# Attention loop in groups of eight heads with token tiles alternating, bias and maximum in one vector operation

## Chip, cores and metric

One core of one Trainium2 chip. The metric is device time in microseconds of the whole kernel; the kernel before has a median of 1612.12 us over 3 runs (1607.48 to 1612.37).

## Reference

A trunk of two layers over one sequence of 256 tokens, model width 1024, float32. Layer 0 is a gated recurrence with a dense feed-forward part; layer 1 is an attention with a mixture of 8 experts. The change lies in the attention:

```python
def nsa_attention(xn, w_q, w_o, rel_bias, k_cmp, v_cmp, k_slc, v_slc, k_win, v_win):
    q = proj[..., :N_HEADS * Dh].reshape(B, S, G, R, Dh) * (Dh ** -0.5)     # 16 heads in 2 groups, Dh = 64
    gates = jax.nn.sigmoid(proj[..., N_HEADS * Dh:].reshape(B, S, 3, G, R))
    ...
    o_cmp = jnp.einsum('bgrsc,bcgd->bsgrd', p_c.astype(dt), v_cmp)          # 15 compressed keys
    ...
        s_s = jnp.einsum('bqgrd,bqgnkd->bqgrnk', qb, ks) + bias_s
        p_s = masked_softmax(s_s, mask_s)
        o_s = jnp.einsum('bqgrk,bqgkd->bqgrd', p_s.astype(dt), vs.reshape(B, Q_BLOCK, G, n_sel_tok, Dh))
        s_w = jnp.einsum('bqgrd,bkgd->bqgrk', qb, kw) + bias_w
        p_w = masked_softmax(s_w, mask_w[:, None, None, :])
        o_w = jnp.einsum('bqgrk,bkgd->bqgrd', p_w.astype(dt), vw)
    ...
    o = (gates[:, :, 0, :, :, None] * o_cmp + gates[:, :, 1, :, :, None] * o_s
         + gates[:, :, 2, :, :, None] * o_w)
    return o.reshape(B, S, N_HEADS * Dh) @ w_o
```

At 256 tokens the selection takes every block of 64 keys and the window covers the sequence, so both branches (selected and window) are a full causal softmax with a bias by distance, each with its own keys and values.

## The kernel before

The program is written by hand, engine by engine, with semaphores. Each engine works through its own list in order; a wait holds everything behind it on that engine. DMA on SP's queue streams weights in chunks of 128x2048 into `raw` (7 buffers). ACT rounds each chunk to `whi`, DVE takes the remainder into `wlo` (3 buffers each), and PE multiplies in three passes. A chunk's load waits for `lo_done` of the chunk 7 before it, and ACT's split waits for `pe_used` of the chunk 3 before it.

The attention of layer 1 works on heads of one token tile: 32 steps, n = 0 to 31, where tile b = n // 16 (128 tokens each) and head h = n % 16. Tile 0 sees 128 keys, tile 1 sees 256, so a step in tile 1 has twice the columns (w = 128 (b + 1) for each of the two branches). For a step:
- PE `scores(n)` (L1876): 4 matmuls of 256 columns into bank n % 2.
- DVE adds the bias from `tt` over both branches at once into `Ssb` (L1323), waits for itself, and takes the negated maximum of both branches into `nmx` (L1327).
- ACT takes the exponential of each branch with a summed output (L860) into `Psb`.
- PE transposes the probabilities into bank 2 + n % 2 (L1913), 2 or 4 of them.
- ACT copies them out to `PTs` in `probs_T` (L846 to L851).
- PE `weighted(n)` (L1889): 4 or 8 matmuls of 64 columns into banks 4 to 7, one bank for each branch and half of the heads; both tiles use the same banks.
`Ssb`, `Psb`, `PTs`, the score banks and the transpose banks have two buffers each. PE's order in step n is transposes(n), scores(n+2), weighted(n-1); in step 0 the compressed sums of tile 1 (`compressed_sums`, L1856) come after them, and DVE weighs those in `compressed_out` (L1287) behind step 1.

When tile 0 is through (n = 16), DVE and ACT each copy two of the four result banks into `ov` (L1333, L867), which lies over `qT`, and only then may PE's weighted sums of tile 1 write the banks (`pv_ev`). DVE computes the factors gate / sum in `coefficients` (L1298) and combines tile 0 in four steps of two instructions (`combine`, L1304 and L1309: multiply by the factor of the head, add to `oac`). Four half splits of the w_o chunks C_WO+1 and C_WO+2 (`half_hi` L578, `half_lo` L978) lie in steps 22 to 27. Tile 1 is combined after the loop, straight from PSUM. Then PE transposes `oac` back in two rounds of eight 128x128 blocks (L1929), ACT rounds them to `xTh` (L873), DVE takes the remainder `xTl` (L1348), 1024 columns each time, and the product with w_o begins (`rows_product`, L1590; `rows_pair`, L1605; matmuls L1535 to L1537). After it come the norm, the router and the experts, 42 chunks an expert.

Of the kernel before, what the change touches and what calls it, by code (L numbers as in the profile page):

```python
# [99 lines left out]
def trunk(nc, x, p, g_mix, g_ffn, g_ple, g_final, rg_w_in, rg_conv_w, rg_conv_b, rg_w_a, rg_b_a, rg_w_x,  # L100
# [4 lines left out]
    with ctx:  # L105
# [67 lines left out]
        ov = qT[:, :, :].rearrange("p (r k c) s -> p r k (c s)", r=2, k=2)  # L173
# [150 lines left out]
        nmx_done = sem("nmx_done")  # L324
        P_done = sem("P_done")
        PT_ps = sem("PT_ps")
        PT_done = sem("PT_done")
        pv_ps = sem("pv_ps")
        pv_ev = sem("pv_ev")
# [105 lines left out]
        quarters = [(t, h) for t in range(TB) for h in range(2)]  # L435

# [120 lines left out]
        def _(act):  # L557
# [288 lines left out]
            def probs_T(n):  # L846
                w = 2 * P * (n // H + 1)
                act.wait_ge(PT_ps, n + 1)
                if n >= 2:
                    act.wait_ge(pv_ps, n - 1)  # L850
                nc.scalar.activation(PTs[:, n % 2, 0:w], ps[:, 2 + n % 2, 0:w], ACT.Copy).then_inc(PT_done, 1)  # L851

            for n in range(TB * H):
                b, h = divmod(n, H)
# [8 lines left out]
                if n:  # L863
                    probs_T(n - 1)
                if n == H:
                    act.wait_ge(pv_ps, H)
                    nc.scalar.activation(ov[:, 1, :, :], ps[:, 6:8, :], ACT.Copy).then_inc(pv_ev, 1)  # L867
                if H + 6 <= n < H + 10:
                    half_hi(C_WO + 1 + (n - H - 6) // 2, n % 2)
            probs_T(TB * H - 1)  # L870
            for t in range(TB):
                act.wait_ge(oT_ps, t + 1)
                nc.scalar.activation(xTh[:, :, P * t:P * t + P],  # L873
                                     ps[:, 2 * t:2 * t + 2, :].rearrange("p a (b n) -> p (a b) n", n=P),
# [80 lines left out]
        def _(dve):  # L955
# [339 lines left out]
            def coefficients(b):  # L1295

                dve.wait_ge(P_done, H * (b + 1))
                link(v.reciprocal(cf[:, b, 1:3, :], rs[:, b, :, :]))  # L1298
                link(v.tensor_tensor(cf[:, b, 1:3, :], cf[:, b, 1:3, :],
                                     gt[:, b, H:3 * H].rearrange("p (a h) -> p a h", a=2), ALU.mult))  # L1300

            def combine(b, br, k, src):

                link(v.tensor_tensor(ov[:, br, k, :].rearrange("p (h d) -> p h d", d=DH),  # L1304
                                     src.rearrange("p (h d) -> p h d", d=DH),
                                     by_head(cf[:, b, 1 + br, 8 * k:8 * k + 8], DH), ALU.mult))
                to = oac[:, b, BANK * k:BANK * (k + 1)]
                o_count[0] += 1
                v.tensor_tensor(to, ov[:, br, k, :], to, ALU.add).then_inc(o_done, 1)  # L1309
                dve.wait_ge(o_done, o_count[0])  # L1310

            o_count = [0]
# [3 lines left out]
            for n in range(TB * H):  # L1316
                b, h = divmod(n, H)
# [4 lines left out]
                bias = tt[:, h, S - w:S].unsqueeze(1).broadcast_to([P, 2, w])  # L1322
                v.tensor_tensor(Ssb[:, n % 2, :, 0:w],  # L1323
# [206 lines left out]
        def _(pe):  # L1530
# [374 lines left out]
            for n in range(TB * H):  # L1905
# [14 lines left out]
                if n:  # L1920
                    weighted(n - 1)
# [206 lines left out]
```

## Time and profile before

| | |
|---|---|
| median of 3 runs | 1612.12 us |
| lowest to highest | 1607.48 to 1612.37 us |
| profiled execution | 1611.26 us, span 1609.2 us |
| mean granted clock of PE | 0.976 of full speed |
| PE busy | 1541.8 us (96%) |
| DVE busy | 1250.6 us (78%) |
| ACT busy | 1039.8 us (65%) |
| moved by DMA | 448.22 MB, mean 279 GB/s |
| chain that ended last | PE 84%, DVE 7%, DMA 3%, ACT 3% |

Times are from the span's start. Busy is the time in which an engine had an instruction; matmuls are pipelined, so a busy PE may still have room. The idle time behind a row in brackets is what came before it, with what ended it. PEclk is the clock granted to PE as a share of full speed.

### The profile page before, as it was taken

What the parts mean: (1) busy time and instruction counts of PE and PEld (TensorE: products, weight loads), DVE (VectorE), ACT (ScalarE), POOL (GpSimd) and SP (SyncE); (2) the same over time, 40 slices, a digit from 0 to 9 for tenths busy, and PEclk for the clock granted to TensorE, in tenths of its full rate; (3) what the DMA queues carried; (4) which work ended last, traced back from release to release, by engine and by line L of the source; (5) the groups of instructions that cost most, each with busy time, mean ns of one, the idle gap of its engine ahead of it and who ended that gap; (6) DMA issues with size and microseconds to landing.
All of it is one profiled execution on the core that took longest, in us unless ns stands there. A gap on an engine that the chain in (4) does not pass through costs nothing.

```text
span 1609.2 us, 21619 instructions
## 1 busy us (share of the span) xinstructions
PE 1541.8 (96%) x8115; PEld 1306.7 (81%) x8115; DVE 1250.6 (78%) x1031; ACT 1039.8 (65%) x989; POOL 25.2 (2%) x36
## 2 busy tenths in 40 slices
PE   7899999999777899999999999999999999999997
PEld 7889999889667678888888888888888888888886
DVE  6864444667458578898898898888889889888886
ACT  5744343466356457787777777777777777777774
POOL 1000000010000000000000000000000000000000
PEclk9999999989779989999999999999999999999999
DMA  9559855465201459999999999999999999999970
GB/s 303 192 131 234 282 185 188 152 200 189 79 1 53 151 204 368 369 347 362 370 345 362 370 352 353 371 349 348 383 346 351 381 350 348 379 352 351 374 292 26
DMA packets 209374, 448.22 MB, mean 279 GB/s; under 512 B 9308, under 2 KB 53692, under 8 KB 209325
## 3 DMA queue, kind: packets, MB, share of 16 engines
q1 hardware_dynamic: 204780, 431.41, 75.9%
q0 software_dynamic: 4112, 15.34, 4.1%
q10 hardware_dynamic: 432, 0.79, 0.2%
q8 instruction: 35, 0.57, 0.1%
q14 instruction: 15, 0.11, 0.0%
HBM read 442.26 MB, written 5.24 MB: 278 GB/s over the span
## 4 chain that ended last, share of the span: by engine, by line
PE 84%; DVE 7%; DMA 3%; ACT 3%; issue 1%; SPq 1%; DVEq 0%; ACTq 0%
PE ps L1535 23%; PE ps L1537 22%; PE ps L1536 22%; PE ps L1564 3%; PE ps L1566 3%; PE ps L1565 3%; DMA raw<-in_ffn_w_gu_dram 2%; DVE wlo L968 2%; PE ps L2011 2%; DMA raw<-in_rg_w_in_dram 1%; ACT whi L569 1%; DVE Ssb L1323 1%; DVE nmx L1327 1%; PE ps L1553 1%; PE ps L1913 1%
## 5 line engine op out<-in xcount | busy, mean ns | idle before, releaser
L968 DVE TENSOR_TENSOR wlo<-raw,whi 128x2048 fp32r<-128x2048 f32 (+1 forms) x408 | 929.7, 2282 | 250.9 <-ACT whi L569 248.6
L569 ACT ACTIVATE whi<-raw 128x2048 fp32r<-128x2048 f32 (+1 forms) x408 | 778.2, 1909 | 366.0 <-PE ps L1537 263.6
L1535 PE MATMUL ps<-whi,xeh 128*128 128x512 f32 x896 | 359.6, 401 | 1.6 <-DVE xel L1407 1.6
L1537 PE MATMUL ps<-whi,xel 128*128 128x512 f32 x896 | 354.8, 396 | 0.0
L1536 PE MATMUL ps<-wlo,xeh 128*128 128x512 f32 x896 | 354.4, 396 | 0.0
L1537 PEld LDWEIGHTS ps<-whi,xel 128*128 128x128 f32 x896 | 169.0, 189 | 40.2
L1535 PEld LDWEIGHTS ps<-whi,xeh 128*128 128x128 f32 x896 | 169.0, 189 | 39.1 <-issue 1.8
L1536 PEld LDWEIGHTS ps<-wlo,xeh 128*128 128x128 f32 x896 | 169.1, 189 | 37.6
L1535 PE MATMUL ps<-whi,hth 128*128 128x512 f32 x448 | 178.8, 399 | 0.0
L1564 PE MATMUL ps<-xTh,whi 128*128 128x256 f32 x608 | 174.7, 287 | 4.1 <-ACT xrp L658 1.9
L1537 PE MATMUL ps<-whi,htl 128*128 128x512 f32 x448 | 177.4, 396 | 0.0
L1536 PE MATMUL ps<-wlo,hth 128*128 128x512 f32 x448 | 177.3, 396 | 0.0
L1565 PE MATMUL ps<-xTl,whi 128*128 128x256 f32 x608 | 173.0, 285 | 0.0
L1566 PE MATMUL ps<-xTh,wlo 128*128 128x256 f32 x608 | 173.0, 285 | 0.0
L1564 PEld LDWEIGHTS ps<-xTh,whi 128*128 128x128 f32 x608 | 117.6, 193 | 6.2 <-issue 4.9
L1565 PEld LDWEIGHTS ps<-xTl,whi 128*128 128x128 f32 x608 | 117.6, 193 | 0.5
L1566 PEld LDWEIGHTS ps<-xTh,wlo 128*128 128x128 f32 x608 | 117.6, 193 | 0.0
L1537 PEld LDWEIGHTS ps<-whi,htl 128*128 128x128 f32 x448 | 84.5, 189 | 20.1
L1536 PEld LDWEIGHTS ps<-wlo,hth 128*128 128x128 f32 x448 | 84.5, 189 | 19.3
L1535 PEld LDWEIGHTS ps<-whi,hth 128*128 128x128 f32 x448 | 84.5, 189 | 19.3
L1535 PE MATMUL ps<-whi,xTh 128*128 128x512 f32 (+1 forms) x160 | 60.9, 380 | 5.9 <-DVE xTl L1101 4.0
L1536 PE MATMUL ps<-wlo,xTh 128*128 128x512 f32 (+1 forms) x160 | 60.1, 375 | 0.0
(307 smaller groups left out, 1505.9 us busy)
## 6 DMA issues: line engine op xcount, KB each, us to landing
raw<-in_moe_w_gu_dram SPq DMA_DIRECT2D x224, 1024.0 KB, 5.3
raw<-in_moe_w_down_dram SPq DMA_DIRECT2D x112, 1024.0 KB, 5.2
raw<-in_ffn_w_gu_dram SPq DMA_DIRECT2D x24, 1024.0 KB, 5.9
raw<-in_ffn_w_down_dram SPq DMA_DIRECT2D x12, 1024.0 KB, 5.0
raw<-in_rg_w_in_dram SPq DMA_DIRECT2D x8, 1024.0 KB, 13.2
raw<-in_ple_w_gate_dram SPq DMA_DIRECT2D x8, 1024.0 KB, 4.9
raw<-in_rg_w_out_dram SPq DMA_DIRECT2D x4, 1024.0 KB, 13.2
raw<-in_nsa_w_q_dram SPq DMA_DIRECT2D x4, 1024.0 KB, 5.5
```

Of the source, the lines that this page charges most:

```text
L569: nc.scalar.activation(whi[:, n % SPL, 0:width], raw[:, n % RAW, 0:width], ACT.Copy)\
L968: v.tensor_tensor(wlo[:, n % SPL, 0:width], raw[:, n % RAW, 0:width], whi[:, n % SPL, 0:width].bitcast(F32), ALU.subtract).then_inc(lo_don ...
L1323: v.tensor_tensor(Ssb[:, n % 2, :, 0:w], ps[:, n % 2, :].rearrange("p (r s) -> p r s", r=2)[:, :, 0:w], bias, ALU.add).then_inc(S_done, 1)
L1327: v.tensor_reduce(nmx[:, n % 2, :], Ssb[:, n % 2, :, 0:w], AX.X, ALU.max, negate=True)\
L1535: mm(to, sh, mh_, start=start, stop=False)
L1536: mm(to, sh, ml_, start=False, stop=False)
L1537: return mm(to, sl, mh_, start=False, stop=stop)
L1553: last = nc.tensor.transpose(ps[:, bank(t, h), P * k:P * k + P], xn[:, t, o:o + P], ident)
L1564: mm(to, wh[:, k, cs], xTh[:, k, :], start=a, stop=False)
L1565: mm(to, wh[:, k, cs], xTl[:, k, :], start=False, stop=False)
L1566: last = mm(to, wl[:, k, cs], xTh[:, k, :], start=False, stop=z)
L2011: last = nc.tensor.transpose(ps[:, 4, P * f:P * f + P], hm[:, j % 2, P * f:P * f + P], ident)
```

## The change

- Order of the steps: four groups of eight heads with the token tile alternating (tile 0 heads 0 to 7, tile 1 heads 0 to 7, tile 0 heads 8 to 15, tile 1 heads 8 to 15). The weighted sums of a group go to the banks 4 + 2 br + b, so the tiles no longer share a bank within two neighbouring groups, and the wait for a copy at n = 16 is gone.
- Bias and maximum: one `tensor_tensor_reduce` for each branch writes -(score + bias) and its minimum; the exponential takes scale -1. The wait of DVE for its own sum goes.
- Copies of the transposed probabilities: in the first eight steps all on DVE, later the even steps on ACT and the odd ones on DVE.
- PE's order in a step: scores(n+2), transposes(n-1), weighted(n-3).
- Combination from PSUM into `part_sum`, a group at a time, inside the next group: factors at its step 1, weighing at steps 3 and 4, adding at 5 and 6. The fourth group's lies after the loop.
- Half splits of C_WO+1 and C_WO+2: ACT at steps 2, 4, 6, 8, DVE at 4, 6, 8, 10.
- Tail: transposes back in four quarters of 512 columns placed between the last weighted sums, the fourth one behind the first product with w_o.

```diff
+        def attend(n):
+            k, i = divmod(n, 8)
+            return k % 2, 8 * (k // 2) + i
+        rows_bank = (0, 1, 2, 4)
+        def by_act(n):
+            return n >= 8 and n % 2 == 0
...
@@ ACT
-                act.wait_ge(nmx_done, n + 1)
+                act.wait_ge(S_done, n + 1)
...
-                    last = nc.scalar.activation(Psb[:, n % 2, br, 0:w], Ssb[:, n % 2, br, 0:w], ACT.Exp,
+                    last = nc.scalar.activation(Psb[:, n % 2, br, 0:w], Ssb[:, n % 2, br, 0:w], ACT.Exp, scale=-1.0,
                                                 bias=nmx[:, n % 2, br:br + 1], accum_out=rs[:, b, br, h:h + 1])
...
+                if n and by_act(n - 1):
+                    wp = 2 * P * (attend(n - 1)[0] + 1)
+                    act.wait_ge(PT_ps, n)
+                    act.wait_ge(pv_ps, n - 2)
+                    nc.scalar.activation(PTs[:, (n - 1) % 2, 0:wp], ps[:, 2 + (n - 1) % 2, 0:wp], ACT.Copy)\
+                        .then_inc(PTa_done, 1)
+                if n in (2, 4, 6, 8):
+                    half_hi(C_WO + 1 + (n - 2) // 4, (n // 2 - 1) % 2)
...
@@ DVE
+            def copy_PT(n):
+                wp = 2 * P * (attend(n)[0] + 1)
+                dve.wait_ge(PT_ps, n + 1)
+                if n >= 2:
+                    dve.wait_ge(pv_ps, n - 1)
+                v.tensor_copy(PTs[:, n % 2, 0:wp], ps[:, 2 + n % 2, 0:wp]).then_inc(PTv_done, 1)
...
+                for br in range(2):
+                    last = v.tensor_tensor_reduce(Ssb[:, n % 2, br, 0:w], ps[:, n % 2, S * br:S * br + w],
+                                                  tt[:, h, S - w:S], -1.0, 3e38, ALU.add, ALU.min,
+                                                  nmx[:, n % 2, br:br + 1])
+                last.then_inc(S_done, 1)
                 if n == 1:
                     compressed_out(1)
...
+                if n >= 2 and not by_act(n - 2):
+                    copy_PT(n - 2)
+                k, step = (n - 8) // 8, n % 8
+                if k >= 0 and step == 1:
+                    coefficients(k)
+                if k >= 0 and step in (3, 4):
+                    weigh(k, step - 3)
+                if k >= 0 and step in (5, 6):
+                    gather_branch(k, step - 5)
+                if n in (4, 6, 8, 10):
+                    half_lo(C_WO + 1 + (n - 4) // 4, (n // 2) % 2)
+            if not by_act(NA - 2):
+                copy_PT(NA - 2)
+            copy_PT(NA - 1)
+            coefficients(3)
...
+            for i in range(3):
+                rows_lo(i)
+            for br in range(2):
+                weigh(3, br)
+            for br in range(2):
+                gather_branch(3, br)
+            rows_lo(3)
...
@@ PE
+            for n in range(NA):
+                if n + 2 < NA:
                     scores(n + 2)
                 if n == 0:
                     compressed_sums(1, 4)
+                if n:
+                    transposes(n - 1)
+                if n >= 3:
+                    weighted(n - 3)
+            pe.wait_ge(S_done, NA)
+            rows_back(0)
+            transposes(NA - 1)
+            weighted(NA - 3)
+            rows_back(1)
+            weighted(NA - 2)
+            rows_back(2)
+            weighted(NA - 1)
             pe.wait_ge(lo_half, 2)
+            rows_product(C_WO, 0, low_banks, xTh, xTl, True, ready=(oT_done, 2)).then_inc(pe_used, 1)
+            rows_back(3)
+            rows_product(C_WO + 1, 2, low_banks, xTh, xTl, False).then_inc(pe_used, 1)
+            rows_pair(C_WO + 2, 4, low_banks, xTh, xTl, between=N_FFN1, second=(oT_done, 4))
```

## Rows read from the trace of the kernel before

**Rows 1.** Stretches: us; busy (x) of PE, PEld, DVE, ACT, POOL; clock, DMA, GB/s

```profile
441.70:451.00 9.30, 6.72 (x24) 5.51 (x23) 3.21 (x9) 2.65 (x10) 0.00 (x0) 0.60 0.01 3
451.00:475.00 24.00, 20.69 (x160) 19.60 (x161) 13.08 (x30) 17.15 (x75) 0.00 (x0) 0.93 0.00 1
475.00:512.00 37.00, 28.49 (x226) 26.93 (x225) 31.64 (x46) 27.47 (x80) 0.00 (x0) 0.91 0.18 58
512.00:521.60 9.60, 5.44 (x36) 4.34 (x36) 7.15 (x11) 2.08 (x4) 0.00 (x0) 0.78 0.00 1
1000.00:1560.00 560.00, 560.00 (x2504) 454.69 (x2503) 494.46 (x304) 413.36 (x280) 3.75 (x4) 1.00 1.00 361
```

**Rows 2.** Groups of DVE by form, whole span: count | busy us, mean ns | idle before

```profile
L1021 DVE SCALAR_TENSOR_TENSOR xn<-X,rstd,gain 128x512 f32<-128x512 f32 x24 | 16.9, 748 | 0.3
...
L1323 DVE TENSOR_TENSOR Ssb<-ps,tt 128x512 f32<-128x512 f32 x16 | 11.0, 688 | 3.3 <-PE ps L1886 3.1
...
L1323 DVE TENSOR_TENSOR Ssb<-ps,tt 128x256 f32<-128x256 f32 x16 | 6.8, 424 | 9.0 <-PE ps L1886 9.0
...
L978 DVE TENSOR_TENSOR wlo<-raw,whi 128x1024 fp32r<-128x1024 f32 x4 | 4.9, 1215 | 0.0
...
L1121 DVE TENSOR_TENSOR_SCAN r_<-a_,i_ 128x256 f32<-128x256 f32 x4 | 2.4, 672 | 0.0
...
L1270 DVE TENSOR_TENSOR sc<-ps,cbias 128x120 f32<-128x120 f32 x4 | 1.1, 281 | 0.1
...
L1298 DVE RECIPROCAL cf<-rs 128x32 f32<-128x32 f32 x2 | 0.7, 348 | 1.2 <-ACT Psb L860 1.2
```

**Rows 3.** Groups of ACT by form, whole span, same columns

```profile
L860 ACT ACTIVATE Psb<-Ssb,nmx 128x256 f32<-128x256 f32 x32 | 16.0, 501 | 9.6 <-DVE nmx L1327 9.5
...
L860 ACT ACTIVATION_READ_ACCUMULATOR Psb<-Ssb,nmx 128x1 f32 x64 | 12.1, 188 | 0.0
...
L838 ACT ACTIVATE ec<-sc 128x240 f32<-128x240 f32 x2 | 0.8, 403 | 8.7 <-DVE sc L1272 8.7
```

**Rows 4.** Order in time from 446 us: start, us, engine, line, form [idle <- releaser]

```profile
446.36 3.28 PE L1856 MATMUL ps<-vcb,ecT 128*128 128x256 f32 x8
449.68 1.29 DVE L1287 TENSOR_TENSOR xn<-ps,cf 128x512 f32<-128x512 f32 x2 [4.90 <-PE ps L1856]
450.88 0.42 DVE L1323 TENSOR_TENSOR Ssb<-ps,tt 128x256 f32<-128x256 f32 x1
```

**Rows 5.** Order in time, PE in token tile 0, from 454 us

```profile
454.06 0.95 PE L1897 MATMUL ps<-vn,PTs 128*128 128x64 f32 x4
...
459.23 0.40 PE L1913 MATMUL ps<-sq,Psb 128*128 128x128 f32 x2
...
459.94 0.56 PE L1897 MATMUL ps<-vn,PTs 128*128 128x64 f32 x4
```

**Rows 6.** Order in time at the change of token tile, from 475 us

```profile
475.47 1.23 DVE L1333 COPY qT<-ps 128x1024 f32<-128x1024 f32 x1 [2.73 <-PE ps L1897]
...
479.81 1.11 PE L1913 MATMUL ps<-sq,Psb 128*128 128x128 f32 x4 [4.38 <-ACT Psb L860]
```

**Rows 7.** Order in time, PE in token tile 1, two heads from 506 us

```profile
506.35 0.66 PE L1913 MATMUL ps<-sq,Psb 128*128 128x128 f32 x4 [0.20 <-ACT Psb L860]
...
508.15 0.61 PE L1913 MATMUL ps<-sq,Psb 128*128 128x128 f32 x4
```

**Rows 8.** Order in time, end of the loop and tail, from 510 us

```profile
510.00 0.69 DVE L1327 TENSOR_REDUCE nmx<-Ssb 128x2 f32<-128x512 f32 x1
...
514.45 0.69 DVE L1304 TENSOR_TENSOR qT<-ps,cf 128x512 f32<-128x512 f32 x1 [2.02 <-PE ps L1897]
...
521.63 0.77 PE L1535 MATMUL ps<-whi,xTh 128*128 128x512 f32 x1 [0.23 <-DVE xTl L1348]
...
523.05 0.63 PE L1535 MATMUL ps<-whi,xTh 128*128 128x512 f32 x1
...
525.22 0.40 PE L1536 MATMUL ps<-wlo,xTh 128*128 128x512 f32 x1
```

More of the change, by code:

```diff
@@ L435, in trunk, with wait_copied @@
         quarters = [(t, h) for t in range(TB) for h in range(2)]
+        NA = TB * H
+        def attend(n):
[4 more added lines that the diff above has]
+            return n >= 8 and n % 2 == 0
+        def wait_copied(eng, n):
+            mine = sum(by_act(m) for m in range(n + 1))
+            if by_act(n):
+                eng.wait_ge(PTa_done, mine)
+            else:
+                eng.wait_ge(PTv_done, n + 1 - mine)
         def plain_banks(t, h):
@@ L1293, in _ @@
             compressed_softmax(1)
[L1295 to L1310, printed above, removed]
@@ L1603, in rows_last, with rows_pair @@
                     rows_half(w, k0, bank, sh, sl, t, h).then_inc(half_ps if t + h < 2 else pe_used, 1)
-            def rows_pair(n, k0, bank, sh, sl, shift=0, between=None):
+            def rows_pair(n, k0, bank, sh, sl, shift=0, between=None, second=None):
                 wa = arrive(n, 2, shift)
                 for t in range(TB):
+                    if t and second:
+                        pe.wait_ge(*second)
                     last = rows_part(wa, k0, bank, sh, sl, t)
@@ L1887, in scores, with transposes @@
                 last.then_inc(S_ps, 1)
-            def weighted(n):
-                b, h = divmod(n, H)
-                pe.wait_ge(PT_done, n + 1)
-                if n == H:
-                    pe.wait_ge(pv_ev, 2)
-                for br in range(2):
-                    for k in range(b + 1):
-                        o = P * ((b + 1) * br + k)
-                        last = mm(ps[:, 4 + 2 * br + h // 8, DH * (h % 8):DH * (h % 8) + DH], PTs[:, n % 2, o:o + P],
-                                  vn[:, br, P * k + DH * (h // 8):P * k + DH * (h // 8) + DH],
-                                  start=k == 0, stop=k == b)
-                last.then_inc(pv_ps, 1)
-            scores(0)
-            scores(1)
-            pe.wait_ge(sc_done, 2)
-            for n in range(TB * H):
-                b = n // H
+            def transposes(n):
+                b, h = attend(n)
                 pe.wait_ge(P_done, n + 1)
                 if n >= 2:
-                    pe.wait_ge(PT_done, n - 1)
+                    wait_copied(pe, n - 2)
                 for br in range(2):
@@ L1914, in _, with weighted, rows_back @@
                 last.then_inc(PT_ps, 1)
-                if n + 2 < TB * H:
+            def weighted(n):
+                b, h = attend(n)
+                wait_copied(pe, n)
+                if n % 8 == 0 and n >= 16:
+                    pe.wait_ge(o_done, n // 8 - 1)
+                if n == 0:
+                    pe.wait_ge(oc_ev, 4)
+                for br in range(2):
+                    for k in range(b + 1):
+                        o = P * ((b + 1) * br + k)
+                        last = mm(ps[:, 4 + 2 * br + b, DH * (h % 8):DH * (h % 8) + DH], PTs[:, n % 2, o:o + P],
+                                  vn[:, br, P * k + DH * (h // 8):P * k + DH * (h // 8) + DH],
+                                  start=k == 0, stop=k == b)
+                last.then_inc(pv_ps, 1)
+            def rows_back(i):
+                t, g = quarters[i]
+                pe.wait_ge(o_done, (1, 3, 2, 4)[i])
+                for k in range(4):
+                    o = BANK * g + P * k
+                    last = nc.tensor.transpose(ps[:, rows_bank[i], P * k:P * k + P], oac[:, t, o:o + P], ident)
+                last.then_inc(oT_ps, 1)
+            scores(0)
+            scores(1)
+            pe.wait_ge(sc_done, 2)
+            for n in range(NA):
+                if n + 2 < NA:
                     scores(n + 2)
```

110 lines of the change are left out of this document (39 added, 71 removed).

## Prediction

> **What bounds the kernel now.** I read the views in this order: busy time by stretch, then the groups of instructions by form, then the order in time. [rows 1] shows where the change acts and where its gain would have to survive. In the experts' stage (1000 to 1560 us) PE is busy in every microsecond at a granted clock of 1.00: whatever moves earlier before it moves the end by as much. From 441.7 to 521.6 us no engine is full. These 80 us are the attention loop and its tail. PE is busy 56 of the first 70 us of it, DVE 48, ACT 47, the clock is granted at 0.60 in the first 9 us, and in the last 9.6 us PE is busy 5.4 at 0.78. So the stage is a loop of waits, and I split it at four places:
> - Start. The bias of head 2 begins at 450.88, since DVE sits 4.90 us waiting for the compressed sums (3.28 us of PE), which stand behind the transposes of head 0 [rows 4].
> - Token tile 0: a head takes 1.27 us of PE from its transposes (459.23) to the end of its weighted sum (459.94 + 0.56) [rows 5]; 1.2 where the next weight load overlaps. The 24 us from 451 have a granted clock of 0.93 [rows 1].
> - The change of tile at head 16: DVE waits 2.73 us to copy 1024 columns out of PSUM, and PE stands 4.38 us [rows 6].
> - Token tile 1: a head takes 1.80 us of PE (506.35 to 508.15) [rows 7], but the 37 us from 475 hold only 28.5 us of PE beside 31.6 of DVE [rows 1]. Tail: the last maximum ends at 510.69, DVE then waits 2.02 us for the last weighted sum, and the first product with w_o starts at 521.63 [rows 8].
>
> From 450.88 to 510.69 the 30 remaining heads take 59.8 us, and the tail 10.9 us.
>
> **The cost of one fused operation.** Now a head costs DVE one sum and one maximum over both branches: 2 x 0.69 in tile 1 [rows 2, 8] and 2 x 0.42 in tile 0 (the maximum taken as long as the sum, as in tile 1) [rows 2], and 0.03 to 0.04 between starts: 1.46 and 0.90. The change puts two fused instructions there, one for each branch, of 256 and 128 columns. No row shows one. Its lower end is a plain sum of that width: 0.424 for 256 columns; for 128 the row of 120 columns (0.281) gives 0.29 [rows 2]. What the output of the maximum adds I take from the one place where an engine has both: on ACT the exponential of 256 columns with a summed output takes 0.501 and one of 240 without takes 0.403 [rows 3]; less 16 columns that is 0.09. So I take 0.424 + 0.09 + 0.03 = 0.55 and 0.29 + 0.09 + 0.04 = 0.42 each: 1.10 a head in tile 1 (before 1.46), 0.84 in tile 0 (before 0.90). The upper end is the recurrence that DVE already runs, 0.672 for 256 columns [rows 2], 0.25 above the plain sum.
> The Trainium skill, VectorE: DVE Perf Modes, section Two Vector instructions with no wait between them, says that an operation with an accumulator output is two instructions. If the second ran alone, the case is rival 2 below.
>
> **The loop, step by step.** PE's order becomes: scores of n+2 (wait for the fused pair n), transposes of n-1 (wait for exp n-1), weighted sum of n-3 (wait for its copy). Two things queue that did not before. A copy on DVE (all in the first group, odd heads later) waits for the weighted sum two heads back to free its buffer, and the next fused pair stands behind it; and scores(n+2) wait for that pair. With 0.07 for each signal (an estimate; the sums end at 449.64 and DVE goes on at 449.68 [rows 4]), a pair of heads in tile 1 is: weighted sum ends, 0.07, copy 0.72 (512 columns, as a sum of that width), fused pair 1.10, 0.07, one head of PE 1.80: 3.76 us, against 3.60 of PE alone. In tile 0: 0.07 + 0.46 + 0.84 + 0.07 + 1.20 = 2.64. DVE's other work adds only where the slack is used up. After an odd head it adds in full: coefficients (a reciprocal of half of the 0.348 and a product, 0.5 together), one weighing and one addition of 512 columns (0.72 each), 1.9 a group. After an even head a 0.72 hides under PE's 1.80, while a half split of w_o (1.215 [rows 2]) does not in groups 0 and 1.
> - Start: without the transposes ahead of them the sums end near 448.2, compressed_out (1.29 [rows 4]) ends at 449.7, and head 2 starts there: 1.2 earlier.
> - Group 0 (heads 2 to 7, tile 0): DVE has 6 x (0.84 + 0.46) and two half splits of 1.25 = 10.3; PE at the half clock, where a weighted sum takes 0.95 for 0.56 [rows 5], adds about 1.2. It ends at 461.2.
> - Group 1 (tile 1): bound by DVE at first, with copies, two splits and coefficients 6.0 us to the end of fused pair 10; then 4.9 and 4.5 for two heads each with weighing and adding, and 2.7 to the start of group 2: 18.0.
> - Group 2 (tile 0): 4 x 2.64 + 1.9, and 1.8 for the weighted sums of tile 1 that still come: 14.3.
> - Group 3 (tile 1): 3.4 for two heads with the copy and the coefficients, 1.1 for fused pair 26, 4.1 and 4.5 for the next four heads, 1.8 for the last with its addition: 14.9.
> The last fused pair ends at 461.2 + 47.2 = 508.4, only 2.3 us before today's 510.69. What the removed 4.4 us stop and the shorter DVE work give is mostly given back: to the new chain through the copies, and to the combination, of which three of four parts (8.6 us of weighing and adding) now lie in the loop; before it was two of four there and two in the tail.
>
> **The tail.** After 508.4 PE has transposes 30 and weighted sum 28 (1.3), rows back 0 (0.45), transposes 31, weighted sum 29, rows back 1, weighted sum 30, rows back 2, weighted sum 31: 5.7 us. DVE in that time: copy 29, copy 31 (behind weighted sum 29), coefficients, two subtractions of 512 columns: 5.85. The product starts 5.9 us after 508.4, at 514.3, against 521.6: 7.3 earlier. The last weighing and adding (2.9) and the third subtraction lie beside the 24 matmuls of the first product (5.5 us), so only rows back 3, 0.45 us, stands on PE's path. Before, the first seven matmuls of that product ran at the half clock, 0.63 against 0.40 each [rows 8], about 0.2 x 7 = 1.3; PE now comes out of work, not out of a 4 us hole, so I count that as gained. Sum: 7.3 - 0.45 + 1.3 = 8.2 us. The row splits, memsets and the router behind it wait on PE's products as before and move along. The half splits of w_o come some 40 us earlier, and with them the two weight loads on SP's queue that wait for their buffers; nothing queues behind these, and DMA moves only 1 to 58 GB/s in this stage [rows 1].
> The profiled execution took 1611.26 (span 1609.2), 0.9 below the median of 1612.12. 1611.3 - 8.2 = 1603.1; on the median's footing **1604**.
>
> **Rivals.**
> 1. The output of the minimum costs nothing: 0.09 less on 60 fused operations, of which some 85% lie on DVE's path, 4.3 us more: 1599.7. For it: the maximum today runs at the rate of a sum. Against: ACT's pair of rows.
> 2. Given back, so that little is left. Either the reading of the result is an instruction of its own that nothing overlaps (0.188 as on ACT [rows 3] in place of 0.09: 5.1 us more, 1609), or the clock falls in group 2, where PE waits for DVE in every pair (a tile 0 head 1.1 us longer, 4 pairs, 4.4 us: 1608.4). Against the clock: today PE waits as much in each pair of tile 0 and keeps 0.93 [rows 1].
> 3. Slower: the fused operation runs at the recurrence's rate, since it too feeds each element into a running value. 256 columns then take 0.672 + 0.09 + 0.03 = 0.79, 128 take 0.55; with 16 x 0.48 + 14 x 0.26, 85% of it, 9.6 us: 1613.6; with the read of 0.188 as well 1618.4. It decides from 0.71 us for 256 columns on (8.2 us over 51 operations is 0.16 more than my 0.55). Against: the recurrence has a product and a sum inside its loop, the minimum one step, and the maximum today runs at full rate.
> The Trainium skill, Vector Engine (DVE) Microarchitecture Reference, section Points that are easy to get wrong, says that a scalar_tensor_tensor with two SBUF sources not in bf16 runs at half rate; taken for this form it speaks for rival 3. The trace has that instruction with 512 float32 columns from two SBUF tensors at 0.748 us [rows 2], not near twice the 0.688 of a sum, so I give it no extra weight.
> 4. The change does not shorten the tail because the product waits for DVE: copy 31 and both subtractions are 0.15 us behind PE in my sum; each extra 0.72 in front of them costs itself. This is inside the forecast's width.
>
> **How the numbers follow.** Forecast (1601 to 1607) 0.46; rival 1 0.16; rival 2 0.24; rival 3 0.14. A measurement of this kernel tells about 0.3%, 4.8 us, from no change, so the line for faster is 1607.3. Faster: most of the forecast (0.42) and rival 1: 0.58. Same: the rest, rival 2 and the nearer end of rival 3: 0.33. Slower: 0.09. Range: from just below rival 1, 1598.5, to the nearer end of rival 3, 1613; the farther end and surprises on the fast side are what is left out.
>
> **What would show it.** The duration and spacing of the fused instructions: 0.55 and 0.42 between starts. In the waits: DVE's copies waiting for weighted sums, PE's scores waiting for the fused operation, no stop at a change of group. The last fused pair 66 us after the first scores, the first product 6 us later at 0.40 a matmul, and everything from the experts on shifted by one amount. Wrong would be: a fused operation above 0.71, a granted clock below 0.9 between 456 and 514, or a product with w_o that starts more than 8 us after the last fused pair.

## The result and the profile after

The changed kernel takes 1594.15 us (median of 4 runs, 1593.02 to 1594.47), beside 1610.69 us for the kernel before on the same chip: ratio 0.9898, 95% interval 0.9882 to 0.9914, 16.5 us faster. The forecast was 8.2 us, with a range that ended at 1598.5. The sign was right, the size half of what came.

First the stretches of the changed kernel, cut at its own stages (same columns as [rows 1]): start, loop, tail, what follows, experts.

```profile
441.70:449.00 7.30, 6.39 (x28) 5.50 (x27) 2.86 (x15) 2.25 (x9) 0.00 (x0) 0.69 0.02 3
449.00:477.00 28.00, 24.05 (x197) 22.92 (x198) 22.16 (x86) 21.00 (x72) 0.00 (x0) 1.00 0.23 75
477.00:499.50 22.50, 19.62 (x164) 18.66 (x163) 17.19 (x74) 15.62 (x60) 0.00 (x0) 1.00 0.01 1
499.50:505.30 5.80, 5.75 (x52) 5.62 (x53) 2.98 (x7) 3.35 (x8) 0.00 (x0) 1.00 0.01 3
505.30:545.00 39.70, 33.66 (x194) 28.04 (x194) 25.40 (x46) 16.29 (x26) 2.53 (x4) 0.96 0.42 142
1000.00:1560.00 560.00, 559.06 (x2502) 452.17 (x2500) 495.34 (x310) 410.48 (x282) 3.75 (x4) 1.00 0.97 350
```

The granted clock is 1.00 from 449 to the product, where it was 0.93, 0.91 and 0.78 [rows 1]. PE is busy 5.75 of 5.80 us of tail, before 5.44 of 9.60. The experts' stage is as full as it was, and from the first product with w_o to the end of the span both kernels take the same: 1609.2 - 521.63 = 1087.6 us before, 1592.5 - 505.32 = 1087.2 after. So nearly the whole gain was made ahead of the product: 16.3 us in the profiled runs, of which 0.3 lie ahead of the first exponential (444.02 before, 443.69 after).

The groups by form that replace the sum and the maximum of [rows 2], and the copies (count | busy us, mean ns | idle before):

```profile
L1351 DVE CUSTOM_DVE_ANT_0 Ssb<-ps,tt 128x256 f32<-128x256 f32 x32 | 12.1, 420 | 0.3
L1351 DVE CUSTOM_DVE_ANT_0 Ssb<-ps,tt 128x128 f32<-128x128 f32 x32 | 7.8, 285 | 1.5 <-PE ps L1925 1.3
L1340 DVE COPY PTs<-ps 128x512 f32<-128x512 f32 x8 | 5.5, 690 | 8.3 <-PE ps L1949 8.3
...
L1351 DVE DVE_READ_ACCUMULATOR2_ANT nmx<- 128x1 f32 x64 | 5.3, 83 | 0.0
L1340 DVE COPY PTs<-ps 128x256 f32<-128x256 f32 x12 | 5.1, 423 | 5.1 <-PE ps L1949 4.8 <-PE ps L1936 0.3
```

A fused row is as long as the plain sum of its width (0.420 beside 0.424). The durations hide what is new, which the order in time on DVE in token tile 1 shows (start, us, engine, line, form):

```profile
465.22 0.42 DVE L1351 CUSTOM_DVE_ANT_0 Ssb<-ps,tt 128x256 f32<-128x256 f32 x1
465.56 0.08 DVE L1351 DVE_READ_ACCUMULATOR2_ANT nmx<- 128x1 f32 x1
465.56 0.42 DVE L1351 CUSTOM_DVE_ANT_0 Ssb<-ps,tt 128x256 f32<-128x256 f32 x1
465.91 0.08 DVE L1351 DVE_READ_ACCUMULATOR2_ANT nmx<- 128x1 f32 x1
...
468.16 0.69 DVE L1340 COPY PTs<-ps 128x512 f32<-128x512 f32 x1 [0.75 <-PE ps L1949]
468.77 0.68 DVE L1329 TENSOR_TENSOR xn<-qT,xn 128x512 f32<-128x512 f32 x1
469.48 0.42 DVE L1351 CUSTOM_DVE_ANT_0 Ssb<-ps,tt 128x256 f32<-128x256 f32 x1
...
472.43 0.69 DVE L1340 COPY PTs<-ps 128x512 f32<-128x512 f32 x1 [0.87 <-PE ps L1949]
473.03 0.28 DVE L1351 CUSTOM_DVE_ANT_0 Ssb<-ps,tt 128x128 f32<-128x128 f32 x1
```

Where DVE doesn't wait for its own result, the next instruction starts before the row in front ends: a fused pair of 256 columns takes 465.91 - 465.22 = 0.69 (2 x 0.34), one of 128 columns 0.42 (448.65 to 449.07), a copy of 512 columns 473.03 - 472.43 = 0.60, and the read of the minimum lies wholly beside the next fused operation. Behind the addition at 468.77, for whose end DVE waits, the next one starts 0.71 later. (An instruction is called linked here when DVE waits on a semaphore for its end before it starts the next one.) The kernel before had both kinds already, side by side:

```profile
490.91 0.69 DVE L1327 TENSOR_REDUCE nmx<-Ssb 128x2 f32<-128x512 f32 x1
491.51 0.68 DVE L1323 TENSOR_TENSOR Ssb<-ps,tt 128x512 f32<-128x512 f32 x1
492.23 0.69 DVE L1327 TENSOR_REDUCE nmx<-Ssb 128x2 f32<-128x512 f32 x1
```

From the maximum, which nothing on DVE waits for, to the next sum it is 0.60; from the sum, for which the maximum waits, it is 0.72.

In the changed kernel the copies wait: 0.75 and 0.87 us for a weighted sum (L1949). The view of waits from 441 to 515 sums them (engine, what waited, for whom: us, times, longest):

```profile
DVE PTs L1340 <- PE ps L1949: 13.1, 13, 2.8
ACT PTs L880 <- PE ps L1949: 11.5, 12, 1.5
PEld ps L1924 <- DVE nmx L1351: 9.0, 12, 1.4
...
PE ps L1924 <- DVE nmx L1351: 7.2, 11, 1.3
```

Both new queues of the forecast are there: copies behind weighted sums, scores behind the fused pair. The end of the loop and the tail, which answer to [rows 8]:

```profile
499.01 0.42 DVE L1351 CUSTOM_DVE_ANT_0 Ssb<-ps,tt 128x256 f32<-128x256 f32 x1
...
504.25 1.00 PE L1949 MATMUL ps<-vn,PTs 128*128 128x64 f32 x8
...
505.32 0.47 PE L1572 MATMUL ps<-whi,xTh 128*128 128x512 f32 x1
505.63 0.40 PE L1573 MATMUL ps<-wlo,xTh 128*128 128x512 f32 x1
```

The last fused pair ends at 499.43, and the product starts 5.9 us later; from its second matmul on each takes the full clock's 0.40.

### The profile page after: what moved, and what is told of

Read it like the earlier page. It is cut to its first block, busy times and chain, and to the rows that moved or that the text cites. A ratio compares the mean times of both kernels' runs of the same rounds, so it can differ in the third digit from the quotient of the medians.

```text
span 1592.5 us, 21691 instructions
## 1 busy us (share of the span) xinstructions
PE 1535.8 (96%) x8115; PEld 1299.9 (82%) x8115; DVE 1243.2 (78%) x1120; ACT 1032.4 (65%) x970; POOL 25.3 (2%) x36
## 4 chain that ended last, share of the span: by engine, by line
PE 86%; DVE 6%; DMA 3%; ACT 2%; issue 1%; SPq 1%; DVEq 0%; ACTq 0%
PE ps L1572 23%; PE ps L1574 23%; PE ps L1573 23%; PE ps L1601 3%; PE ps L1603 3%; PE ps L1602 3%; DMA raw<-in_ffn_w_gu_dram 2%; DVE wlo L982 2%; PE ps L2061 2%; DMA raw<-in_rg_w_in_dram 1%; PE ps L1949 1%; ACT whi L589 1%; PE ps L1590 1%; PE ps L1924 1%; PE ps L2034 1%
## 6 DMA issues: line engine op xcount, KB each, us to landing
raw<-in_rg_w_in_dram SPq DMA_DIRECT2D x8, 1024.0 KB, 13.1
raw<-in_rg_w_out_dram SPq DMA_DIRECT2D x4, 1024.0 KB, 13.3
```

## The experiments

All runs are compared with the kernel before on the same chip; its medians there were 1610.96, 1611.36, 1611.08 and 1610.68. "To the product" is the time from the first exponential to the first matmul with w_o in the profiled run: 77.6 us before, 61.6 after. The first exponential itself moves between 440.5 and 444.0 from run to run, which is why the text counts from it. "The loop" is the time from the start of fused pair 2 to the end of the last one (with two operations: from the sum to the last maximum). It repeats well: 50.78 us in the changed kernel, 50.85 and 50.81 in the two runs below that leave the loop alone. The medians are blunter: the 95% interval of a ratio spans about 2.5 us to either side, so medians that lie less than about 3 us apart don't tell two runs apart.

**First question: what is each part worth?** Sum and maximum as two operations again, in the changed kernel.

```diff
-                for br in range(2):
-                    last = v.tensor_tensor_reduce(Ssb[:, n % 2, br, 0:w], ps[:, n % 2, S * br:S * br + w], ...
+                v.tensor_tensor(Ssb[:, n % 2, :, 0:w], ..., bias, ALU.add).then_inc(S_done, 1)
+                dve.wait_ge(S_done, n + 1)
+                v.tensor_reduce(nmx[:, n % 2, :], Ssb[:, n % 2, :, 0:w], AX.X, ALU.max, negate=True)
```

> The changed kernel with one part undone: bias sum over both branches, DVE's wait for itself, then the negated maximum, as before; order, copies, combination and tail stay changed. Theory (the fused operation was the mis-sized step: it costs 0.22 and 0.34 us between starts, where I had 0.42 and 0.55): DVE's part of a head goes from 0.43 and 0.69 back to 0.90 and 1.46 us, the chain through the copies becomes longer than PE's own work again, 3 us more in group 0, about 6.6 in groups 1 and 3, 2 in group 2: 8 to 13 us slower than the changed kernel, 1602 to 1607, near my forecast. Rival (the reordering gives the gain, the fusion little): less than 3 us slower, under 1597.

Measured: 1598.64 us, ratio 0.9925 (0.9908 to 0.9941), 66.4 us to the product. The fusion is worth 4.5 us in the new loop, less than the 8 to 13 expected. The kernel that keeps the old operations still beats my forecast of 1604, though they are heavier on DVE than the price I had put on the fused ones (1.46 for 1.10 a head in tile 1). That points to more than the price of the fused operation, but it doesn't prove it: in this run TensorE's scores wait for the sum alone (0.72 in tile 1), where the forecast had them wait for the whole fused pair.

The opposite: the kernel before with the fused operation alone.

> The kernel before with one part done: only the fused operation in place of sum and maximum, order, copies, combination and tail as before. Theory: before, the loop over two heads (transposes, scores, sum and maximum, exponential) is longer than PE's work; with 0.7 us less of DVE in it in tile 1 and 0.4 in tile 0 it falls to PE's 1.8 and 1.2 a head; the stop at the change of tile and the tail stay: 5 to 8 us faster than before, 1603 to 1606. Rival (fusion is worth nothing without the new order): within 2 us of before.

Measured: 1602.44 us, ratio 0.9945 (0.9928 to 0.9962), 70.8 to the product. 8.5 us, more than in the new loop; the loop alone is 52.7 us for 59.8. It leaves the stop at the change of tile (21.7 us from exponential 16 to 24, where the next run, with the same eight heads of tile 1 in these steps, takes 15.4) and a tail of 10.9 us where the changed kernel has 5.9.

The order of the token tiles back to 0, 0, 1, 1, with the banks taken by group, so that neighbours still don't share one:

```diff
-            return k % 2, 8 * (k // 2) + i
+            return k // 2, 8 * (k % 2) + i
...
-                        last = mm(ps[:, 4 + 2 * br + b, DH * (h % 8):DH * (h % 8) + DH], PTs[:, n % 2, o:o + P],
+                        last = mm(ps[:, 4 + 2 * br + n // 8 % 2, DH * (h % 8):DH * (h % 8) + DH], PTs[:, n % 2, o:o + P],
...
```

> The changed kernel without the alternation of token tiles: groups of eight heads in the order tile 0 heads 0 to 7, tile 0 heads 8 to 15, tile 1 heads 0 to 7, tile 1 heads 8 to 15; neighbouring groups still use different result banks. Theory: what removes the stop of 4.4 us at the change of tile are the separate banks and the combination by groups, not the alternation itself, so this is within 1.5 us of the changed kernel. Rival: the alternation spreads DVE's and ACT's heavy heads beside PE's light ones and is worth 2 us or more.

Measured: 1593.51 us, ratio 0.9887 (0.987 to 0.9903), 61.4 to the product. Alternation is worth nothing by itself. The stop is gone without it (PE stands 0.6 us at most between 466 and 480), so what removes it are the groups with banks of their own and the combination inside the next group; no run separates these two.

The tail undone: all weighted sums first, then the four transposes back, three of which the change had placed between them.

```diff
             pe.wait_ge(S_done, NA)
-            rows_back(0)
             transposes(NA - 1)
             weighted(NA - 3)
-            rows_back(1)
             weighted(NA - 2)
-            rows_back(2)
             weighted(NA - 1)
+            for i in range(4):
+                rows_back(i)
...
```

On DVE the last group is weighed and added before any subtraction.

> The changed kernel with its tail undone: PE takes all weighted sums first, then the four rows back, then the products; DVE weighs and adds the last group before any subtraction. Theory: the first product starts some 3 us later, 8.5 to 9 us after the last fused pair in place of 5.8, PE stands 3 to 4 us and the product starts at the half clock (1.3 us): 3 to 5 us slower than the changed kernel, 1597 to 1599. Rival (the tail is hidden, since the product has other work to wait for): within 1 us.

Measured: 1594.78 us, ratio 0.9902 (0.9885 to 0.9918); tail 9.1 us, 63.7 to the product. The tail is 3.2 us longer, as expected, but the median moves by 0.6 only, where 3 to 5 was expected. The stretch ahead of the loop was 1.2 us shorter in the profiled run, and rows back 3 no longer stands behind the product. The rest of the difference I can't place; the two intervals overlap enough to hold the 3.2.

The start: transposes of head 0 ahead of the scores of head 2, after the first two exponentials.

```diff
             for n in range(NA):
+                if n == 0:
+                    pe.wait_ge(P_done, 2)
+                    transposes(0)
                 if n + 2 < NA:
                     scores(n + 2)
...
```

> The changed kernel with the start undone: PE takes transposes 0 ahead of the scores of head 2 and the compressed sums, after the exponentials of heads 0 and 1, which leaves PE a hole of about 1.5 us there. Theory (the unbroken PE work of scores and sums brings the clock up at once: 3.4 us after the first exponential, where before it took 12): with the hole the clock stays at its lower level through several heads of group 0: 3 to 6 us slower than the changed kernel. Rival (only the hole itself counts): 1.5 to 2 us slower, clock up as in the changed kernel.

Measured: 1595.39 us, ratio 0.9905 (0.9888 to 0.9921), 64.4 to the product. The hole costs 2.8 us in the trace, 1.2 by the medians, all of it before head 2. The granted clock rises 6.2 us after the first exponential (at 447.88) instead of 2.6 (at 446.25 in the changed kernel), but both times before the loop starts, and the loop is the same. So this run does not show what the clock is worth inside the loop. A bound comes from the rows of the kernel before: in its loop the clock was at the half level from 452.58 to 455.99 and from 476.47 to 483.30, and PE was busy in 3.3 and 3.5 us of that. At the full level this work takes half the time at best, so by this estimate the clock makes up at most 3.4 of the 9.0 us by which the loop became shorter.

**Second question: where did I count too much?** The overlap seen above, taken away: DVE waits for the end of every fused operation.

```diff
                     last = v.tensor_tensor_reduce(...)
+                    if br == 0:
+                        link(last)
                 last.then_inc(S_done, 1)
+                dve.wait_ge(S_done, n + 1)
```

> The changed kernel, with DVE waiting on a semaphore for each fused operation to finish before it starts the next instruction; nothing else changes. Theory (half of what I mis-sized is that unlinked DVE instructions start before the one in front has ended: 0.22 and 0.34 between starts at durations of 0.28 and 0.42): the spacing becomes 0.35 to 0.40 and 0.50 to 0.55, and the kernel 2 to 5 us slower than the changed one, 1596 to 1599. Rival (the spacing does not matter since DVE has slack everywhere): within 1 us of the changed kernel.

Measured: 1594.99 us, ratio 0.9907 (0.9888 to 0.9926), 63.8 to the product: 2.2 us in the trace, and 3.0 in the loop (53.8), with the clock at 1.00 all through it. The median rises by 0.8 only, which is what the rival expected; the medians don't decide it. Then the same with every copy on DVE waited for too:

```diff
                 v.tensor_copy(PTs[:, n % 2, 0:wp], ps[:, 2 + n % 2, 0:wp]).then_inc(PTv_done, 1)
+                wait_copied(dve, n)
```

> The changed kernel with VectorE waiting for the end of every fused operation, as in the run that linked them, and for the end of each of its 20 copies of probabilities. It measures whether the overlap of neighbouring VectorE instructions is the part of the loop that my durations counted twice. If so: 20 copies by some 0.1 us (a copy's duration 0.69 against 0.60 from its start to the next instruction's) beside the 2.2 us that the linked fused operations added: product at 65 to 66.5 us after the first exponential (changed kernel 61.6, fused operations linked 63.8), 1596 to 1598 us. If the copies' overlap lies beside TensorE's work: 63.8 and 1595 as with the fused operations alone linked.

Measured: 1598.0 us (1594.05 to 1600.35), ratio 0.9914 (0.9901 to 0.9928), 67.4 to the product. The six runs are far apart: two took 1594.05 and 1594.23, as the changed kernel, and the profiled one took 1599.58. DVE in order of time in this kernel:

```profile
471.81 0.69 DVE L1340 COPY PTs<-ps 128x512 f32<-128x512 f32 x1 [0.55 <-PE ps L1953]
472.54 0.69 DVE L1329 TENSOR_TENSOR xn<-qT,xn 128x512 f32<-128x512 f32 x1
473.27 0.42 DVE L1352 CUSTOM_DVE_ANT_0 Ssb<-ps,tt 128x256 f32<-128x256 f32 x1
473.62 0.08 DVE L1352 DVE_READ_ACCUMULATOR2_ANT nmx<- 128x1 f32 x1
473.73 0.42 DVE L1352 CUSTOM_DVE_ANT_0 Ssb<-ps,tt 128x256 f32<-128x256 f32 x1
```

The rows are as long as before, the starts are 0.46 apart for 0.34 and 0.73 for 0.60: the copy's 0.72 of the forecast is the spacing of a linked instruction. To the product that gives back 5.8 us in the trace and 3.8 by the medians, with intervals that overlap. Its stretches show a second thing:

```profile
449.00:463.00 14.00, 10.30 (x70) 9.47 (x71) 12.25 (x43) 10.89 (x36) 0.00 (x0) 0.89 0.22 75
463.00:477.00 14.00, 12.53 (x94) 12.26 (x93) 11.01 (x32) 8.38 (x29) 0.00 (x0) 0.87 0.23 76
477.00:490.00 13.00, 11.02 (x92) 10.47 (x91) 9.21 (x41) 7.69 (x32) 0.00 (x0) 1.00 0.00 1
```

The granted clock is at the half level from 459.80 to 466.63, where the changed kernel has 1.00. So a run with the copies alone linked:

> The changed kernel with VectorE waiting for the end of each of its 20 copies and for none of the fused operations. With the fused ones alone linked the product stood 2.2 us later and the median 0.8 higher, with both linked 5.8 and 3.8, at a granted clock of 0.89 and 0.87 in the first half of the loop. If the copies' overlap is worth what its rows say (20 times 0.1): 1 to 2 us more to the product and 1595 to 1596.5 us. If the 3 us between those two runs were the clock: no change, 1594 to 1594.8.

Measured: 1594.86 us, ratio 0.9898 (0.9881 to 0.9916), 64.3 to the product: 2.6 us in the trace, 0.7 by the medians. Its clock was 0.91 and 0.97 in the same two stretches. In the traces the two links nearly add up (2.2 + 2.6 = 4.8 of 5.8); the medians (0.8, 0.7 and 3.8) are too close to their noise to say. In the half of the loop with the clock at 1.00 in all four kernels (start of head 16 to the end of the last fused pair) it is 26.40 us in the changed one, 27.13 with the copies linked, 27.64 with the fused operations, 28.40 with both, and 29.2 in my forecast. The two runs that leave the loop alone have 26.4 there too.

**Third question: is this loop as good as its parts?** Every copy but the last on ScalarE:

```diff
-            return n >= 8 and n % 2 == 0
+            return n < NA - 1
...
```

> The changed kernel with the copies of the transposed probabilities all on ACT (but the last one). In the changed kernel DVE waits 13.1 us for weighted sums in front of these copies and PE waits 7.2 us for the fused operation behind them. Theory (that chain is what is left of the loop's waits): with the copies gone from DVE, the scores no longer wait, ACT carries 1.6 us a head in tile 1 against PE's 1.8, and the kernel is 2 to 5 us faster than the changed one, 1589 to 1592. Rival (ACT becomes the bound, since its exponentials now stand behind each copy's wait for the weighted sum): no change or up to 4 us slower.

Measured: 1586.63 us, ratio 0.985 (0.9834 to 0.9867), 57.0 to the product: 7.5 us, more than the 2 to 5 expected. Then TensorE's order of the kernel before, in the changed one:

```diff
             for n in range(NA):
+                transposes(n)
                 if n + 2 < NA:
                     scores(n + 2)
                 ...
-                    transposes(n - 1)
-                if n >= 3:
-                    weighted(n - 3)
+                    weighted(n - 1)
...
```

The tail changes with it: the first three rows back stand together, ahead of the last weighted sum.

> The changed kernel with PE's old order inside a step: transposes(n), scores(n+2), weighted(n-1), in place of scores(n+2), transposes(n-1), weighted(n-3). Theory (the longer lag keeps PE from waiting on exponentials and copies): PE again waits at each transposes for its exponential and at each weighted sum for its copy, some 0.2 us a head: 4 to 8 us slower than the changed kernel. Rival (once the fused operation is there the order does not matter): within 1.5 us.

Measured: 1590.9 us, ratio 0.9879 (0.9862 to 0.9895), 58.9 to the product: 3.3 us faster, where 4 to 8 slower was expected. It starts 2.1 us later (exponential 2 at 7.6 for 5.5) and is 4.9 us shorter from there to the product. Both together, with the new start kept (scores of head 2, compressed sums, then transposes of head 0):

> The changed kernel with TensorE's new start kept (scores of head 2, then the compressed sums, then transposes of head 0) and from head 1 on the old order (transposes of a head, scores two ahead, weighted sum one back). The order theory: in the changed kernel a head's weighted sum stands three heads back while the copies have two buffers, so each copy waits for a weighted sum that TensorE has not reached; with the old order the stretch from the third exponential to the product was 51.2 us against 56.1, but that run had the old start, 2.1 us later. So this one takes 56.5 to 57 us from the first exponential to the first product (changed kernel 61.6) and 1589 to 1590 us in all. The rival, that the later start was part of why the loop ran faster (a fuller clock or more heads in hand): product at 58.9 and 1591, as with the old start.

Measured: 1586.92 us, ratio 0.9856 (0.9841 to 0.987), 56.6 to the product, as expected (the total came 2 us below the expected 1589). The waits of the copies for weighted sums are gone; the longest sums of waiting between 441 and 515 are now

```profile
ACT Psb L873 <- DVE nmx L1351: 13.0, 19, 3.8
ACT xTh L887 <- PE ps L1959: 8.7, 2, 6.7
DVE Ssb L1351 <- PE ps L1925: 5.5, 9, 1.2
```

and PE waits for the copies of five heads only (3.0 us). With that order and the copies of heads 8 to 30 on ScalarE:

> As the run with the new start and the old order after it, and ScalarE copies the probabilities of heads 8 to 30 (VectorE those of heads 0 to 7 and 31). If VectorE's copies are still part of the chain in this order, about as in the run with all copies on ScalarE (4.6 us less to the product): product at 53 to 55 us after the first exponential, 1584 to 1587 us. If the order has already taken away what the copies cost, both cure the same wait: product at 56.5 to 57, 1589 to 1590. If ScalarE becomes late (two exponentials and a copy in every head, and the copy stands in front of the next exponential): slower than that, 1592 or more.

Measured: 1586.28 us, ratio 0.9848 (0.9835 to 0.9861), 55.9 to the product. That is 0.8 us in the trace and nothing clear by the medians: the order and the move of the copies cure the same wait. Is it the order, or the number of buffers that the copies have? The changed kernel in its own order with three buffers (the copy then waits for the weighted sum three heads back):

```diff
-        PTs = sb("PTs", [P, 2, BANK], where=at)
+        PTs = sb("PTs", [P, 3, BANK], where=at)
...
-                if n >= 2:
-                    dve.wait_ge(pv_ps, n - 1)
+                if n >= 3:
+                    dve.wait_ge(pv_ps, n - 2)
...
```

> The changed kernel with its own order on TensorE and three buffers for the copied probabilities in place of two, so that a copy waits for the weighted sum three heads back. If the two buffers are what makes this order slow: the waits of the copies for weighted sums (13.1 us on VectorE and 11.5 on ScalarE from 441 to 515) vanish, first product at 56.5 to 58 us after the first exponential (changed kernel 61.6, old order with the new start 56.6), 1587 to 1589.5 us. If the order itself is slow, because TensorE stands at the scores of two heads ahead until the fused pair is done and has the weighted sums behind them: product at 59.5 or later, 1591.5 to 1594.

Measured: 1587.74 us, ratio 0.9857 (0.9837 to 0.9877), 55.9 to the product. Waits from 441 to 515 in this run:

```profile
DVE PTs L1340 <- PE ps L1936: 6.7, 8, 2.0
PEld ps L1924 <- DVE nmx L1351: 4.4, 7, 1.3
ACT PTs L880 <- PE ps L1936: 3.4, 7, 0.6
```

The copies wait for their transposes (L1936), as they must, and no longer for a weighted sum; the scores' wait for the fused pair halves with it. One more buffer is worth 6.4 us by the medians and 5.7 in the trace. In the old order it is worth nothing:

> The kernel with the new start and the old order after it, and three buffers for the copied probabilities. There the copies waited for no weighted sum, so a third buffer should be worth nothing: product at 56.3 to 57 us after the first exponential, 1586.5 to 1587.5 us. If the buffers mattered there too, it is faster by over 0.5 us.

Measured: 1586.89 us, ratio 0.9853 (0.9828 to 0.9877), 56.5 to the product. Last, that order with sum and maximum as two operations:

> As the run with the new start and the old order after it, but sum and maximum as two operations again. It asks what the fusion is worth once TensorE's order no longer holds the copies. If VectorE still sets the pace of a head: 4 to 5 us as in the changed kernel, 1593 to 1595 us, product near 61.5 after the first exponential. If TensorE's heads alone set it: under 1.5 us, 1590 to 1591, product at 57 to 58.

Measured: 1602.17 us, ratio 0.9944 (0.9931 to 0.9957), 70.5 to the product. Both theories missed it: without the fusion the old order loses 15.3 us and is behind the new order by 3.5. The second figure is not firm: the intervals of the two runs overlap (0.9931 to 0.9957, 0.9908 to 0.9941). The four medians in one view:

| | new order on TensorE | old order, new start |
|---|---|---|
| sum and maximum | 1598.64 | 1602.17 |
| fused | 1594.15 | 1586.92 |

In the traces the two unfused kernels are 4.1 us apart at the product, and most of that is not the loop: the loop is 57.7 us in the old order and 56.1 in the new, but the tail is 8.3 us for 5.3. In the old order PE stands before its last weighted sums, the granted clock falls to the half level from 506.75 to 513.58, and a weighted sum takes 1.81 us for 1.00:

```profile
505.95 1.26 PE L1952 MATMUL ps<-vn,PTs 128*128 128x64 f32 x8 [0.74 <-DVE PTs L1341]
507.85 1.81 PE L1952 MATMUL ps<-vn,PTs 128*128 128x64 f32 x8
```

What is left for the order inside the loop is 1.5 us. A likely reading, which no run tests by itself: with heavy DVE work in front of each exponential, transposes one head late give PE something to do; with the fused operation they only hold up the copies.

## Why the prediction missed

The step that failed is "The loop, step by step", and in it the spacings that a pair of heads was built from: 1.10 and 0.84 for a fused pair (tile 1, tile 0) where 0.69 and 0.42 were measured, 0.72 and 0.46 for a copy where 0.60 and 0.34 were. The loop was forecast at 58.7 us and took 50.8. By groups, from the start of fused pair 2 to the end of the last one:

| | start | group 0 | group 1 | group 2 | group 3 | last fused pair ends |
|---|---|---|---|---|---|---|
| forecast | 449.7 | 11.5 | 18.0 | 14.3 | 14.9 | 508.4 |
| changed kernel | 448.65 | 8.5 | 15.9 | 13.1 | 13.3 | 499.43 |
| fused and copies linked | 448.70 | 9.8 | 18.6 | 13.9 | 14.5 | 505.50 |
| three buffers | 447.37 | 7.6 | 13.9 | 12.3 | 11.6 | 492.73 |

- **What bounds the kernel, and where the gain would survive:** right. Behind the product nothing changed but the time at which it stands.
- **Start:** 1.2 us earlier was forecast, 2.2 came (448.65 for 450.88): the compressed sums ended at 447.4, not 448.2, and 0.3 us lie ahead of the first exponential.
- **Cost of the fused operation:** 0.55 and 0.42 between starts forecast, 0.34 and 0.21 measured. The duration was that of a sum, as rival 1 had it. The 0.09 for the minimum's output came from ACT; on DVE it is an instruction of its own of 0.083 us, which does not show in the spacing. The Trainium skill, VectorE: DVE Perf Modes, section Two Vector instructions with no wait between them, has it as two instructions, and the 64 rows agree; rival 2's case, that the second runs alone, did not come.
- **The pair of heads:** 0.72 for a copy and 1.10 for a fused pair were spacings of linked instructions, since in the kernel before each maximum waits for its sum; I added 0.03 to each duration and did not ask what happens behind an instruction that nothing waits for. The trace of the kernel before would have told: behind each maximum of 0.69 the next instruction starts after 0.60, and behind a half split of 1.22 after 1.13, where the forecast has 1.25. PE's head was right: 1.81 (466.05 to 467.86) and 1.16, for 1.80 and 1.20. The run with all of them linked has 56.8 us of loop against 58.7 forecast and 50.8 measured: in the trace it gives back 6.0 of the 7.9 us. By the medians it gives back 3.8, within overlapping intervals, and part of it is the clock, whose share I did not separate. What is clean is the second half, with the clock at 1.00: 29.2 forecast, 28.4 linked, 26.4 changed. So the linked spacings make up 2.0 of those 2.8 us. That the rest is the fused spacing still 0.09 too long (0.55 for 0.46) fits, but no run tests it.
- **DVE as the bound of group 0:** not so. At the measured spacings DVE's six fused pairs, six copies and two half splits take 6 x (0.42 + 0.34) + 2 x 1.13 = 6.8 us of the 8.5 measured. The rest is DVE's waiting in the new queue (for weighted sums, 0.38 us at 451.42 and 0.76 at 454.91); the forecast had 10.3 us of DVE work there and no waiting.
- **Half clock in group 0:** 1.2 us counted, none came: the granted clock rose at 446.25, before the group started at 448.65.
- **The new queues:** forecast and found, at 13.1 and 11.5 us of waiting. I took this chain as the price of the change. The three-buffer run shows that it is the price of one buffer too few.
- **Mostly given back:** wrong. The last fused pair was to end 2.3 us earlier than the last maximum before, and ended 11.3 earlier. The fusion alone shortens the loop by 7.1 us (59.8 to 52.7).
- **Tail:** 5.9 us forecast, 5.9 measured; the product runs at the full clock as forecast. Behind its start 0.4 us were gained where 0.9 stood in the sum.
- **Rivals:** 3 (slower, the recurrence's rate) fell with the first row, 0.420 for 0.672. 2 fell: clock 1.00, no read in the path. 4 fell: PE is full in the tail. 1 was right on the minimum and gave 1599.7 (1599.4 by its own figures, 60 x 0.09 x 0.85 = 4.6), still 5.6 us too slow, since it kept the linked spacings.

The best kernels here are the changed one with all copies on ScalarE (1586.63), with the old order behind the new start (1586.92, with ScalarE's copies 1586.28) or with a third buffer (1587.74): 23 to 25 us under the kernel before, against 16.5 for the change as it was made. Their medians lie too close together to rank them.

## What to carry to other kernels

Before summing a chain, look at whether the rows you price it by were linked, and take starts, not durations: here an instruction that nobody waits for on its own engine cost 0.07 to 0.09 us less than its row says. When an order on one engine moves a consumer one more step back, count the buffers between: with two buffers and a distance of three, the copies waited 25 times in 32 heads, and a third buffer gave 6.4 us. Measure an order again after the operations in it have changed: the new one lost 7.2 us behind the fusion, and without the fusion it lost nothing (it gained 1.5 us in the loop of the traces, and 3.5 by medians too close to tell).

## What the runs showed of the hardware

- A VectorE instruction that waits for nothing on its own engine starts before the row in front ends: 0.34 between starts for a row of 0.42 (256 columns), 0.21 for 0.28 (128), 0.60 for 0.69 (512). Linked, the same are 0.46, 0.33 and 0.73 apart. The Trainium skill, VectorE: DVE Perf Modes, section The DRAIN you can't avoid, says that the gap cannot be skipped by chaining without semaphores and that a semaphore costs nothing extra, and also that a next instruction which is not held starts earlier. These rows agree with the last of the three statements and differ from the first two by 0.12 to 0.13 us an instruction; the measurement decides.
- A fused sum and minimum of 256 columns has a row of 0.420 us, as the plain sum of that width (0.424), and the read of its result (0.083 us) lies beside the next instruction.
- The profiled run with both kinds of DVE instructions linked had a stretch of 6.8 us at PE's half clock in the loop, in a kernel in which PE waited more for DVE (12.1 us of weight loads for 9.0). The run with the copies alone linked had one of 3.4 us, the one with the fused operations alone linked none; why it falls stays open.
